# Attention of a hybrid two-block layer: order of the units, tanh for the sigmoid, and which engine copies what

### What does this kernel compute?

```python
def nsa_window(q, k, v, slopes): ...   # softmax of q k^T * scale - slope * dist, causal, times v
def nsa_selected(q, k, v, idx, slopes): ...   # the same over the selected blocks; 8 of 8 blocks here
...
# stick breaking, for a query with causal keys 0..q-1:
#   z_j = sigmoid(score_j);  w_j = z_j * prod_{l > j} (1 - z_l);  out = sum_j w_j v_j
```

### What was edited?

- The units of a block stand in the order (kind 0, 1, 2) for each head pair, instead of four stick units and then the eight softmax units.
- The sigmoid becomes tanh of half the score on ScalarE, and VectorE makes 0.5 + 0.5 * tanh in place ahead of the scan. ScalarE's table with exp and tanh is loaded once, ahead of the loop.
- The turned weights of kind 1 are copied by VectorE, the others by ScalarE.
- At a block's end TensorE spreads the shares behind the step's turning and values, and VectorE multiplies straight out of PSUM; ScalarE's copy of the shares is gone.
- ScalarE moves all outputs of a head pair behind its stick unit.

```diff
-    units = [(t, n, kind) for t in range(NT) for kinds in ((2,), (0, 1)) for n in range(4) for kind in kinds]
+    units = [(t, n, kind) for t in range(NT) for n in range(4) for kind in range(3)]
...
-    shares = pair(b.s_b, 4)
...
-    first = [i for i in range(N) if units[i][2] != 1]
+    first = [i for i in range(N) if units[i][2] == 0]
...
+    wins = [i for i in range(N) if units[i][2] == 1]
+    others = [i for i in range(N) if units[i][2] != 1]
+
+    def wait_copied(eng, i):
+        if i in wins:
+            eng.wait_ge(copied_d, wins.index(i) + 1)
+        else:
+            eng.wait_ge(copied_a, others.index(i) + 1)
...
 # TensorE, turn(i)
                 if i:
-                    pe.wait_ge(copied, i)
+                    wait_copied(pe, i - 1)
...
 # TensorE, step s, behind the scores
+                if at(s, 3) is not None:
+                    t = block_end(s, 7)
+                    if t is not None:
+                        pe.wait_ge(shared, t + 1)
+                    turn(at(s, 3))
+                if at(s, 4) is not None:
+                    values(at(s, 4))
                 t = block_end(s, 6)
                 if t is not None:
                     pe.wait_ge(widened, 2 * t + 2)
-                    pe.wait_ge(copied, min(s - 3, N))
+                    wait_copied(pe, min(s - 3, N - 1))
                     for kind in range(2):
                         for n in range(4):
                             mm = nc.tensor.matmul(ps_t[:, kind, n * P:n * P + P], wide[kind][:, n * P:n * P + P], b.ident[:],
                                                   start=True, stop=True)
                     mm.then_inc(spread, 1)
-                    if at(s, 4) is not None:
-                        values(at(s, 4))
-                    if at(s, 3) is not None:
-                        pe.wait_ge(shared, t + 1)
-                        turn(at(s, 3))
-                else:
-                    ...
...
 # VectorE, step s, between the softmax scores of unit s and the stick work of unit s-1
+                i = at(s, 3)
+                if i in wins:
+                    k = (units[i][0] + 1) * P
+                    dve.wait_ge(pt_ready, i + 1)
+                    if i >= 2:
+                        dve.wait_ge(pv, 2 * i - 2)
+                    nc.vector.tensor_copy(turned[i % 2][:, :, 0:k], ps_t[:, :, 0:k]).then_inc(copied_d, 1)
...
+                    link(nc.vector.tensor_scalar(w[:, :, 0:k], w[:, :, 0:k], 0.5, 0.5, ALU.mult, ALU.add))
...
-                t = block_end(s, 7)
+                t = block_end(s, 6)
...
-                    dve.wait_ge(shared, t + 1)
-                    dve.wait_ge(o_moved, 8 * (t + 1))
+                    dve.wait_ge(spread, t + 1)
+                    dve.wait_ge(o_moved, 4 * (t + 1))
                     dve.wait_ge(scored, 2 * PER * (t + 1))
-                    link(nc.vector.tensor_tensor(raw, raw, shares.rearrange("p b (n q) -> p b n q", n=4), ALU.mult))
+                    link(nc.vector.tensor_tensor(raw, raw, ps_t[:].rearrange("p b (n q) -> p b n q", n=4), ALU.mult))
+                    nc.vector.sem_inc(shared, 1)
...
 # ScalarE
+            nc.scalar.preload_act_table_set("exp_and_others")
...
-                    nc.scalar.activation(buf(i)[:, :, 0:k], ps_s[i % 2][:, :, 0:k], ACT.Sigmoid, scale=-1.0).then_inc(z_taken, 1)
+                    nc.scalar.activation(buf(i)[:, :, 0:k], ps_s[i % 2][:, :, 0:k], ACT.Tanh, scale=-0.5).then_inc(z_taken, 1)
                 i = at(s, 5)
-                if i is not None and units[i][2]:
+                if stick(i):
...
+                    nc.scalar.copy(raw[:, :, n, :], ps_o[n % 2][:, 0, 0:2 * P].rearrange("p (b q) -> p b q", b=2))
+                    nc.scalar.copy(b.sqT[:, n, t * P:t * P + P], ps_o[n % 2][:, 0, 2 * P:3 * P]).then_inc(o_moved, 1)
-                t = block_end(s, 6)
-                if t is not None:
-                    ...
-                    nc.scalar.copy(shares, ps_t[:]).then_inc(shared, 1)
                 i = at(s, 3)
-                if i is not None:
+                if i in others:
...
-                    nc.scalar.copy(turned[i % 2][:, :, 0:k], ps_t[:, :, 0:k]).then_inc(copied, 1)
+                    nc.scalar.copy(turned[i % 2][:, :, 0:k], ps_t[:, :, 0:k]).then_inc(copied_a, 1)
```

More of the change, by code:

```diff
@@ L1014, in stage_attention @@
     zero = b.small[:, 41:42]
-    (scored, taken, z_taken, p_soft, masked, chain, p_stick, pt_ready, copied, pv, o_moved, fac_made, widened,
+    (scored, taken, z_taken, p_soft, masked, chain, p_stick, pt_ready, copied_a, copied_d, pv, o_moved, fac_made, widened,
      spread, shared, y_made) = (b.sem(f"at_{n}") for n in (
-         "scored", "taken", "ztaken", "psoft", "masked", "chain", "pstick", "ptready", "copied", "pv", "omoved", "fac", "wide",
+         "scored", "taken", "ztaken", "psoft", "masked", "chain", "pstick", "ptready", "copieda", "copiedd", "pv", "omoved", "fac", "wide",
          "spread", "shared", "y"))
@@ L1066, in values @@
                 t, n, kind = units[i]
-                pe.wait_ge(copied, i + 1)
+                wait_copied(pe, i)
                 if i in first and first.index(i) >= 2:
@@ L1180, in _ @@
                         act.wait_ge(pt_ready, i - 4)
-                    nc.scalar.activation(buf(i)[:, :, 0:k], ps_s[i % 2][:, :, 0:k], ACT.Sigmoid, scale=-1.0).then_inc(z_taken, 1)
+                    nc.scalar.activation(buf(i)[:, :, 0:k], ps_s[i % 2][:, :, 0:k], ACT.Tanh, scale=-0.5).then_inc(z_taken, 1)
                 i = at(s, 5)
-                if i is not None and units[i][2]:
+                if stick(i):
                     t, n, kind = units[i]
                     act.wait_ge(pv, 2 * i + 2)
[L1186 to L1192, removed]
-                t = block_end(s, 6)
-                if t is not None:
-                    act.wait_ge(spread, t + 1)
                     if t:
                         act.wait_ge(y_made, t)
-                    nc.scalar.copy(shares, ps_t[:]).then_inc(shared, 1)
+                    nc.scalar.copy(raw[:, :, n, :], ps_o[n % 2][:, 0, 0:2 * P].rearrange("p (b q) -> p b q", b=2))
+                    nc.scalar.copy(b.sqT[:, n, t * P:t * P + P], ps_o[n % 2][:, 0, 2 * P:3 * P]).then_inc(o_moved, 1)
                 i = at(s, 3)
-                if i is not None:
+                if i in others:
                     k = (units[i][0] + 1) * P
```

### What did one profiled run look like?

One profiled execution on the slowest core, in us unless ns is written; L12 is line 12 of the kernel. 1 busy time (PEld: TensorE's weight loads), 2 busy tenths in 40 slices (PEclk: granted clock), 3 DMA queues, 4 the chain that ended last, 5 costly groups with the idle time before them and its releaser, 6 DMA issues. The chain is left out here.

```text
span 2011.8 us, 20347 instructions
## 1 busy us (share of the span) xinstructions
PE 1776.8 (88%) x8295; PEld 1236.0 (61%) x8295; DVE 759.6 (38%) x1177; ACT 512.4 (25%) x818; POOL 53.1 (3%) x80
## 2 busy tenths in 40 slices
PE   6899779999987999999879989998899888888855
PEld 5788635666666888878668776856343343333344
DVE  1663356532145222233542274234332332322344
ACT  3312148721124222222243251322100000000033
POOL 0000011100000000000000000000200000000000
PEclk9889669999988999999989989999999999999988
DMA  8565210022251223220412020235599999999911
GB/s 335 167 254 170 64 43 1 2 93 75 84 167 42 84 84 126 84 84 22 178 63 97 29 84 2 98 155 221 206 427 426 427 427 428 426 427 427 422 42 42
DMA packets 93432, 353.70 MB, mean 176 GB/s; under 512 B 8813, under 2 KB 50457, under 8 KB 77593
## 3 DMA queue, kind: packets, MB, share of 16 engines
q1 hardware_dynamic: 90778, 343.98, 44.2%
q0 software_dynamic: 2560, 8.40, 1.1%
HBM read 343.93 MB, written 6.33 MB: 174 GB/s over the span
## 5 line engine op out<-in xcount | busy, mean ns | idle before, releaser
L549 PE MATMUL up_ps<-up_h,up_w 128*128 128x512 f32 x352 | 137.9, 392 | 5.4 <-DVE up_h L544 5.4
L551 PE MATMUL up_ps<-up_h,up_w 128*128 128x512 f32 x352 | 137.6, 391 | 0.0
L550 PE MATMUL up_ps<-up_h,up_w 128*128 128x512 f32 x352 | 137.6, 391 | 0.0
L544 DVE TENSOR_TENSOR p_w<-ring,p_w 128x1024 fp32r<-128x1024 f32 x60 | 73.5, 1224 | 168.6 <-ACT p_w L589 168.5
L2257 PE MATMUL ex_h<-ring,u_big_tail 128*64 128x512 f32 x512 | 116.5, 603 | 13.2 <-DMA ring<-in_w 12.7
L2257 PE MATMUL ex_h<-s_ab,u_big_tail 128*64 128x512 f32 x400 | 114.7, 596 | 12.3 <-DMA reg_a<-in_w 5.6
L589 ACT CAST p_w<-ring 128x1024 fp32r<-128x1024 f32 x60 | 62.9, 1048 | 127.0 <-PE p_ps L551 84.9
L2228 DVE TENSOR_TENSOR u_big_tail<-ex_x,vcol 128x512 f32<-128x512 f32 x32 | 20.6, 686 | 185.7 <-PE ex_x L2221 185.7
L2462 ACT ACTIVATE u_big_tail<-ex_h 128x512 f32<-128x512 f32 x16 | 9.6, 597 | 306.5 <-PE ex_h L2257 306.5
L544 DVE TENSOR_TENSOR up_w<-ring,up_w 128x1024 fp32r<-128x1024 f32 x44 | 53.9, 1226 | 87.5 <-ACT up_w L589 87.5
L2257 PEld LDWEIGHTS ex_h<-ring,u_big_tail 128*64 128x64 f32 x512 | 39.2, 138 | 76.3 <-issue 75.2
(11 more groups left out here) (491 smaller groups left out, 3602.7 us busy)
## 6 DMA issues: line engine op xcount, KB each, us to landing
ring<-in_w SPq DMA_DIRECT2D x48, 2048.0 KB, 28.6
s_ab<-in_w SPq DMA_DIRECT2D x36, 2048.0 KB, 28.5
ring<-in_w_in SPq DMA_DIRECT2D x15, 2048.0 KB, 9.1
reg_a<-in_w SPq DMA_DIRECT2D x12, 2048.0 KB, 32.2
ring<-in_w_ada SPq DMA_DIRECT2D x16, 1024.0 KB, 4.9
ring<-in_w_ffn_gate SPq DMA_DIRECT2D x11, 1024.0 KB, 5.5
ring<-in_w_ffn_up SPq DMA_DIRECT2D x11, 1024.0 KB, 8.0
ring<-in_w_ffn_down SPq DMA_DIRECT2D x5, 2048.0 KB, 7.9
```

The source lines that it names most:

```text
L544: return engine.tensor_tensor(lo, v, hi.bitcast(F32), ALU.subtract)
L549: nc.tensor.matmul(ps, x[0], y[0], start=start, stop=False)
L550: nc.tensor.matmul(ps, x[0], y[1], start=False, stop=False)
L551: return nc.tensor.matmul(ps, x[1], y[0], start=False, stop=stop)
```

### How long did it take before?

| | |
|---|---|
| median of 3 executions | 2015.95 us (2011.51 to 2017.49) |
| the profiled execution | 2013.52 us, its span 2011.8 us |
| TensorE busy over the span | 1776.8 us (88%) |
| VectorE, ScalarE, GpSimd busy | 759.6, 512.4, 53.1 us |
| attention stage, 269 to 406 us: TensorE, VectorE, ScalarE busy | 122.14, 79.46, 99.45 us of 137.00 |

### What was predicted before the run?

The prediction took TensorE to bound the attention stage, busy 122.14 of 137.00 us. VectorE's and TensorE's work in series would add 21.8 us and 7 us come back: +14 us, 2030 us, range 2012 to 2042 us.

### Did it help?

The kernel now needs 0.97% more time.

The kernel went from a median of 2013.73 us (2008.35 to 2017.49, 4 executions) to 2034.35 us (2031.49 to 2036.3, 4 executions): a ratio of 1.0097, with a 95% interval of 1.0076 to 1.0119, so 20.6 us slower. The profiled execution took 2034.2 us, its span is 2032.5 us.

The account below looks back on a forecast made before the run.

Parts of the forecast that it names:

- a ring between VectorE and TensorE: Attention stage: VectorE's whole work for a head pair and a piece of TensorE's stand in series; 11.5 us a last-block pair.
- a load: Rival theory in the follow-up runs: VectorE simply has too much to do, so extra VectorE work costs its time anywhere.
- 8.1 us of VectorE's work: Last block, per head pair: two softmaxes, two scans, the new affine, the subtraction and the copy, with the joins.
- 3.34 us of TensorE's: Last block, per pair: turning and values behind the copy, 2.04 us, and 1.30 us from scores' start to VectorE's start.
- 1, 5, 7 and 8.8 us: Time the series order was to add in the first, second, third and last block of the attention stage.
- 7 us given back: Attention stage: removing ScalarE's share copies and nearly all its table switches was to return 7 us of TensorE's idle time.
- the prediction's own ring: Attention stage, all four blocks: VectorE's and TensorE's work in series was to add 21.8 us before anything came back.
- 14.9 us: Attention stage: the most that perfect overlap could return, with TensorE busy 122.14 of 137.00 us.

### Why was the prediction right, and which term of it was not?

The forecast was 2030 us, slower by 14 us; it measured 2034.35, slower by 20.6 us, inside the range.

**The main cause.** VectorE's copy of the turned weights of kind 1 closes a ring between VectorE and TensorE. In program order VectorE does, for each pair of heads, the first softmax, the stick-breaking work, the second softmax and only then the copy. There is one PSUM buffer for turned weights, so TensorE can't turn the stick unit before that copy, and the scores that VectorE's next first softmax needs stand behind that turning and its values. With the copy put back on ScalarE alone the kernel took 2012.2 us against 2016.5 before (ratio 0.9987, 0.9973 to 1.0002): the loss goes with the copy. In the trace TensorE waited 21.0 us for it in the stage, and the stage grew by 20.0 us: 12.7 us more idle time of TensorE and 7.2 us more busy time for the same matmuls at a lower granted clock.

**A ring, not a load.** VectorE is busy 95.9 us of the stage's 156.5 after the change, so it isn't full. With 16 further VectorE additions, about 13 us, put in the step where VectorE waits for scores, the kernel took 2030.4 us and lost nothing more; with the same additions put ahead of the copy it took 2050.0 us, and TensorE's wait for the copy was 31.4 us instead of 21.4. This pair of runs decides it. With the copy moved from the units of kind 1 to those of kind 0, which have the same size, VectorE's work was the same and the kernel took 2025.5 us; the wait for the copy fell from 21.0 to 2.7 us. That run is weaker evidence: TensorE was idle as long as before the move (28.8 us against 27.2), now for ScalarE's copies as well, and the gain went with a higher granted clock in three of its seven executions.

**The price of the ring, right in time and partly by luck.** The prediction laid 8.1 us of VectorE's work for a pair of the last block in series with 3.34 us of TensorE's. Measured in one pair were 7.91 us from the start of the first softmax to the end of the copy: the copy was 1.22 us instead of 1.1, the affine 0.69 instead of 0.75, the two scans 2.34 instead of 2.50. TensorE's part was 4.89 us (turning at 399.99 to VectorE's start at 404.88), for the clock was down there. For the four blocks the prediction gave 1, 5, 7 and 8.8 us; the stretches grew by -2.3, 5.8, 6.4 and 7.9 us, and the stretch behind the last scores, which it left out, by 2.2. It also left out that VectorE's work at a block's end stands in the ring: the pair that holds it took 16.48 us, the pair behind it 12.95.

**The term that was mis-sized: 7 us given back.** The prediction valued the loss of the share copies and of nearly all table switches at 7 us of TensorE's idle time. Nothing of it came back: with everything of the change but the copy on VectorE, TensorE was idle 18.5 us in the profiled stage against 14.4 before, 4.0 us more. TensorE's waits for the share copy (4.1 us) did go, and 1.6 us of waits for VectorE's product came in their place; the new order put ScalarE's copies behind late exponentials and a tanh, and TensorE's waits for those copies rose from 3.2 us to 9.4. Without the 7 us the prediction's own ring gives 21.8 us, close to the measured 20.6, but not for its reason alone: it priced the last three blocks as time in series, with no term for a lower clock, and the trace has 12.7 us of waiting and 7.2 us of a lower clock.

**What the prediction left out: the clock.** It put the most that the stage could gain at its idle time, 14.9 us, and no term on TensorE's clock. In the two profiled executions TensorE's busy time in the stage rose from 122.1 to 129.4 us for the same matmuls; with the copy back on ScalarE it was 111.6 us, with a granted clock of 1.00 in the whole stage. Some of the stalls in the ring were followed by stretches at the lower level, and TensorE's part of the ring is then dearer. How much of the 20.6 us this is in the median stays open. Executions of like clock can be compared: four of the kernel before with a mean granted clock of 0.938 or 0.939 over the whole program took 2019.5 to 2020.4 us, and three of the changed kernel with the same, measured at another time, took 2031.5 to 2036.3 us, so an estimate of 11 to 17 us is left at equal mean clock. As the changed kernel had no execution above 0.939, and the kernel before had them up to 0.943, the rest may go with the clock; that it does isn't shown.

### What carries over to other kernels?

Before moving work to an engine with spare time, find its place in that engine's program order and follow both ways round: what it stands behind, who waits for it, and whether that engine's next input stands behind the waiter. An engine that is busy 60% of a stage can still be the bound if its work and its partner's are in series; the sign in the trace is that each of the two waits for the other once a round (here 2.01 us and 5.04 us). To tell such a ring from plain load, put the same extra work once in the engine's wait and once ahead of the suspected step. And set TensorE's busy time for the same matmuls beside its idle time: where the clock differs, two times that agree can hide more waiting, as with the copy put back here.

### What did the runs show of the hardware that was not expected?

A stall did not always lower TensorE's clock. In the changed kernel TensorE waited 3.13 us before the turning at 399.99, and the stretches around it were (us; busy us of PE, PEld, DVE, ACT, POOL; granted clock, DMA share, GB/s):

```profile
389.10:399.90 10.80, 7.45 (x61) 4.32 (x60) 10.35 (x16) 4.68 (x12) 0.00 (x0) 1.00 0.00 0
399.90:404.60 4.70, 4.61 (x28) 2.98 (x28) 0.00 (x0) 1.66 (x2) 0.41 (x1) 0.64 0.01 3
404.60:412.90 8.30, 6.32 (x58) 4.03 (x56) 7.84 (x13) 4.68 (x12) 0.00 (x0) 1.00 0.00 0
```

The granted clock of 0.64 says that a part of 399.90 to 404.60 ran at 1.2 GHz, the lower level, and the rest at 2.4. One pair earlier a wait of 2.23 us was also followed by eight turnings that took 1.85 us instead of 1.06; but the same place in the run with the extra additions in the idle step, after a wait of 2.24 us, kept 1.06 us.

Executions of one kernel differed in their clock too. With all copies on ScalarE and the rest of the change kept, five had a mean granted clock of 0.946 to 0.948 and took 2008.8 to 2010.6 us, five had 0.941 or 0.942 and took 2013.9 to 2018.6 us. The 16 of the kernel before had 0.938 to 0.943. In the profiled execution of the kernel with the copy on ScalarE, of the upper group, the first block ran at 1.00 and took 13.97 us, against 0.61 and 20.05 us before. Three of the seven executions with VectorE copying kind 0 were in the upper group as well, so 8 of these 17, against none of the 16 of the kernel before. So the rest of the change seems to favour the upper group; which part of it does wasn't tried. At 0.941 or 0.942 the kernel with the copy on ScalarE took 2016.6 us in the mean of five and the kernel before 2015.0 us in the mean of seven. So "no difference in the median" is a sum of more waiting and, in half of the executions, a higher clock. The Trainium skill, "TensorE: Matmul & The Clock Gate", section "What's actually happening", says that TensorE runs at half or full rate and that the number of slow matmuls at a kernel's start differs from run to run of the same kernel. Our executions agree in so far as the mean granted clock of one kernel differs between them; where in the kernel it differs they don't show, as each kernel has one profile here.

VectorE's time for an f32 operation depended on where the operand lay. First VectorE's copy out of PSUM in the changed kernel, then two groups of one operation, a product with a constant, in the kernel before (groups by shape, mean ns after the bar):

```profile
L1148 DVE COPY reg_b<-at_t 128x1024 f32<-128x1024 f32 x4 | 4.9, 1219 | 1.3 <-PE at_t L1070 1.3
...
L945 DVE TENSOR_SCALAR u_big<-scr 128x512 f32<-128x512 f32 x8 | 3.4, 424 | 0.0
...
L792 DVE TENSOR_SCALAR s_ab<-p_ps 128x512 f32<-128x512 f32 x4 | 2.8, 692 | 2.5 <-PE p_ps L551 2.5
```

From SBUF (scr) the product took 424 ns, out of PSUM (p_ps) 692 ns. The copy of 128x1024 out of PSUM took VectorE 1219 ns and ScalarE 1014. The Trainium skill, "VectorE: DVE Perf Modes", section "Why PSUM operands drop a tier", says that an f32 operand in PSUM holds VectorE at its single rate, as PSUM has one read port for it. The trace agrees, with 692 ns against 424.
